# 768 columns of the expert input table read as dense panels, its sums picked by one-hot products

### Which function is being tuned?

```python
def peer_ffn(h, peer_wq, peer_keys, peer_u, peer_v):
    ...
    expert_idx = jnp.take_along_axis(cand_idx.reshape(T, PEER_HEADS, TOPK * TOPK), best_pos, axis=-1)
    g = jax.nn.softmax(best_s, axis=-1)
    ...
        u = peer_u[eb]
        a = jax.nn.gelu(jnp.einsum('td,tkd->tk', xb, u), approximate=False)
        return jnp.einsum('tk,tkd->td', wb * a, peer_v[eb])
...
    ffn = peer_ffn(h, peer_wq[l], peer_keys[l], peer_u[l], peer_v[l])
    h = layer_norm(ALPHA * h + ffn, ln2_g[l], ln2_b[l])
```

### Which lines change?

Columns 0 to 767 of `peer_u` are no longer gathered. They come as 128 dense panels (one for each i: 128 experts by 768 columns), TensorE multiplies each by all 256 tokens, and the sums for all 16,384 experts and 256 tokens stay on chip in `s_both` (128 KB in each partition). The gathered rows keep 1280 columns. Then 64 steps of four tokens each pick the sums that a token needs: a one-hot product over j, minus a far number wherever i is not the slot's, and a maximum over i. The rest of the dots runs beside these steps, one in each. Another 64 steps place the weights, over the places of the sums, with both token tiles in this second series. The dense part of `peer_v` is 896 columns (1104 before), the gathered part 1152 (944 before); gathers of v begin as soon as the dots are through. TensorE's own dots by turned rows are gone, and so is the old order of slots.

```diff
+UT = 6
+UD = UT * P
+UG = D - UD
+PANELS = 4
+DENSE_BANKS = (6, 7, 0, 1)
+PAIRS = NKEY // 2
+UROWS = 5
+DOTS_A_TOPK = 12
+EXP_AFTER = 5.2
...
-FD = 1104
...
+FD = 896
 GD = D - FD
...
+PICKS = NT * CHUNKS_T
+STEPS = 2 * PICKS
...
+FAR = 2.0 ** 30
...
             for i in range(NKEY):
+                j = i % PANELS
+                if i == 1:
+                    sp.wait_ge(S("qk_done"), NT * 4 + 1)
+                elif i >= PANELS:
+                    sp.wait_ge(S("up_used"), i - PANELS + 1)
+                set_apart(sp)
+                sp.dma_start(u_pan[j][:, :, :], u_panels[i]).then_inc(panel_in[j], 16)
+
+            for i in range(NKEY):
                 j = i % RAWS
                 if i == 0:
-                    sp.wait_ge(S("topk_done"), NT * PH)
-                elif i == 1:
-                    sp.wait_ge(S("ut_used"), len(pair_list) * BLOCKS)
+                    sp.wait_ge(S("up_used"), NKEY)
+                elif i == 2:
+                    sp.wait_ge(S("tile_opened"), NT)
                 elif i == 3:
-                    sp.wait_ge(S("dots_done"), 2 * PH * TOPK)
+                    sp.wait_ge(S("step_done"), STEPS)
                 elif i >= RAWS:
                     sp.wait_ge(S("panel_done"), i - RAWS + 1)
                 set_apart(sp)
-                sp.dma_start(v_raw[j][:, :], peer_v[i * P:(i + 1) * P, :]).then_inc(vr_in[j], 16)
+                sp.dma_start(v_raw[j][:, :], peer_v[i * P:(i + 1) * P, :]).then_inc(panel_in[j], 16)
...
+            def dense(i):
+
+                bank, at = DENSE_BANKS[i // 2 % 4], i % 2 * SEQ
+                pe.wait_ge(panel_in[i % PANELS], 16 * (i // PANELS + 1))
+                if i % 2 == 0 and i >= 8:
+                    pe.wait_ge(S("s_evac"), i // 2 - 3)
+                for kt in range(UT):
+                    last = mm(ps[:, bank, at:at + SEQ], u_pan[i % PANELS][:, kt, :], h1t[:, kt, :, :],
+                              kt == 0, kt == UT - 1)
+                last.then_inc(S("up_used"), 1)
+
+            def slots_turn(T):
...
+            def differences(s):
+                b = s % 2
+                if s == 1:
+                    pe.wait_ge(S("s_evac"), PAIRS)
+                elif 2 <= s < PICKS + 2:
+                    pe.wait_ge(S("far_ready"), s - 1)
+                elif s >= PICKS + 2:
+                    pe.wait_ge(S("squared"), s - 1)
+                    pe.wait_ge(S("ohc_ready"), s - PICKS - 1)
+                T, t0 = tile_of(s)
+                if t0 == 0:
+                    pe.wait_ge(S("slots_copied"), T + 1)
+                spread = iota_r[:, :].unsqueeze(1).to_broadcast([P, WB, P])
+                if s < PICKS:
+                    for q in range(WB):
+                        mm(ps[:, TURN_BANKS[b], q * P:(q + 1) * P],
+                           ident_b[:, t0 + q:t0 + q + 1].to_broadcast([P, P]), jb[:, T, :], True, True)
+                else:
+                    mm(ps[:, TURN_BANKS[b], :], ident_r[:, :],
+                       neg_ij[T][:, 1, t0:t0 + WB].unsqueeze(2).to_broadcast([P, WB, P]), True, False)
+                    mm(ps[:, TURN_BANKS[b], :], ident_r[:, :], spread, False, True)
+                mm(ps[:, KEY_BANKS[b], :], ident_r[:, :],
+                   neg_ij[T][:, 0, t0:t0 + WB].unsqueeze(2).to_broadcast([P, WB, P]), True, False)
+                mm(ps[:, KEY_BANKS[b], :], ident_r[:, :], spread, False, True).then_inc(S("diff_ready"), 1)
+            def pick(s):
+                T, t0 = tile_of(s)
+                bank = SUM_BANKS[s % 2]
+                pe.wait_ge(S("oh_ready"), s + 1)
+                pe.wait_ge(S("far_ready"), s + 1)
+                if s >= 2:
+                    pe.wait_ge(S("picked_done"), s - 1)
+                mm(ps[:, bank, :], neg_ident_r[:, :], far[s % OHR][:, :, :], True, False)
+                for q in range(WB):
+                    last = mm(ps[:, bank, q * P:(q + 1) * P], oh[s % OHR][:, q, :], tokens_of(T, t0 + q, 1),
+                              False, q == WB - 1)
+                last.then_inc(S("step_done"), 1)
+            def place(s):
+                bank = SUM_BANKS[s % 2]
+                pe.wait_ge(S("oh_ready"), s + 1)
+                pe.wait_ge(S("ohc_ready"), s - PICKS + 1)
+                if s < PICKS + 2:
+                    pe.wait_ge(S("picked_done"), s - 1)
+                else:
+                    pe.wait_ge(S("w_evac"), s - PICKS - 1)
+                for q in range(WB):
+                    last = mm(ps[:, bank, q * P:(q + 1) * P], oh[s % OHR][:, q, :], ohc[s % OHR][:, q, :], True, True)
+                last.then_inc(S("step_done"), 1)
...
+            def tile_open(T):
+                for kt in range(UT):
+                    mm(ps[:, 2 * T + kt // 4, kt % 4 * P:(kt % 4 + 1) * P], h1t[:, kt, T, :], alpha_i[:, :], kt % 4 == 0,
+                       False)
+                mm(ps[:, 2 * T + 1, UD - 512:FD - 512], alpha_i[:, :], h1[:, T, 0:FD - UD], False, False
+                   ).then_inc(S("tile_opened"), 1)
...
+            pe.wait_ge(S("late_consts"), 1)
+            for i in range(1, NKEY):
+                dense(i)
+                if i == SLOTS_AT[0]:
+                    slots_turn(0)
+            differences(0)
+            differences(1)
+            for s in range(STEPS):
+                if s + 2 < STEPS:
+                    differences(s + 2)
...
-                        last = mm(ps[:, 3 * T + n, 0:CW], wt_rows(T, i, 1)[:, 0, :], v_raw[i % RAWS][:, a:b], False,
+                        last = mm(ps[:, 2 * T + n, 0:b - a], w_rows(T, i, 1), v_raw[i % RAWS][:, a:b], False,
...
+            def sums_out(p):
+                act.wait_ge(S("up_used"), 2 * p + 2)
+                if p >= PAIRS - 2 * PH:
+                    act.wait_ge(S("topk_neg"), p - (PAIRS - 2 * PH) + 1)
+                A(s_both[:, :, 2 * p * P:(2 * p + 2) * P].rearrange("p a (i t) -> p i a t", t=P),
+                  ps[:, DENSE_BANKS[p % 4], :].rearrange("p (i a t) -> p i a t", i=2, a=NT), ACT.Copy
+                  ).then_inc(S("s_evac"), 1)
...
+            def square(s):
+                if s >= OHR:
+                    act.wait_ge(S("step_done"), s - OHR + 1)
+                act.wait_ge(S("diff_ready"), s + 1)
+                A(oh[s % OHR][:, :, :].rearrange("p q k -> p (q k)"), ps[:, TURN_BANKS[s % 2], :], ACT.Square,
+                  bias=neg_part[:, 0:1] if s < PICKS else 0.0).then_inc(S("squared"), 1)
+            def far_off(s):
+                A(far[s % OHR][:, :, :].rearrange("p q i -> p (q i)"), ps[:, KEY_BANKS[s % 2], :], ACT.Square,
+                  scale=FAR).then_inc(S("far_ready"), 1)
+            def units(s):
+                act.wait_ge(S("squared"), s + 1)
+                A(oh[s % OHR][:, :, :], oh[s % OHR][:, :, :], ACT.Relu, scale=-1.0, bias=1.0).then_inc(S("oh_ready"), 1)
+            def w_copy(s):
+                act.wait_ge(S("step_done"), s + 1)
+                T, t0 = tile_of(s)
+                A(tokens_of(T, t0, WB), ps[:, SUM_BANKS[s % 2], :].rearrange("p (q i) -> p q i", q=WB), ACT.Copy
+                  ).then_inc(S("w_evac"), 1)
...
+            def dot(n):
+                u, k = divmod(n, TOPK)
+                wait_row(dve, n)
+                if n >= 2:
+                    dve.wait_ge(S("dots_done"), n - 1)
+                T, at = u // PH, u % PH * TOPK + k
+                V.scalar_tensor_tensor(junk[:, n % 2, :], u_rows[n % UROWS][:, :], 1.0, h1[:, T, :],
+                                       ALU.mult, ALU.mult, accum_out=dots_all[:, T, at:at + 1]
+                                       ).then_inc(S("dots_done"), 1)
...
+            def picked_max(s):
+                dve.wait_ge(S("step_done"), s + 1)
+                T, t0 = tile_of(s)
+                V.tensor_reduce(picked[:, T, t0:t0 + WB], ps[:, SUM_BANKS[s % 2], :].rearrange("p (q i) -> p q i", q=WB),
+                                AX.X, ALU.max).then_inc(S("picked_done"), 1)
...
+            def scaled_units(s):
+                if s == PICKS or s == PICKS + CHUNKS_T:
+                    dve.wait_ge(S("coef_copied"), tile_of(s)[0] + 1)
+                dve.wait_ge(S("diff_ready"), s + 1)
+                dve.wait_ge(S("step_done"), s - OHR + 1)
+                T, t0 = tile_of(s)
+                V.scalar_tensor_tensor(ohc[s % OHR][:, :, :],
+                                       ps[:, KEY_BANKS[s % 2], :].rearrange("p (q i) -> p q i", q=WB), 0.0,
+                                       coef_t[:, T, t0:t0 + WB].unsqueeze(2).to_broadcast([P, WB, P]),
+                                       ALU.is_equal, ALU.mult).then_inc(S("ohc_ready"), 1)
...
+            topk(1, scores_of(1), {6 + n: next_dot for n in range(9)})
+            for u in range(2, 2 * PH):
+                topk(u, scores_of(u), {n + 1: next_dot for n in range(DOTS_A_TOPK)})
+            done = 9 + (2 * PH - 2) * DOTS_A_TOPK
+            for s in range(STEPS):
+                if PICKS <= s + 2 < STEPS:
+                    scaled_units(s + 2)
+                if s < PICKS:
```

(268 more changed lines are left out.)

334 lines of the change are left out of this document (77 added, 257 removed).

### What did one profiled run look like?

The page is one execution under the profiler, slowest core; times in us unless marked ns, Lnnn a source line. Parts: engine busy times, 40 slices in busy tenths (PEclk is TensorE's granted clock), DMA queues, the critical chain, the costliest instruction groups (busy, mean ns, idle before and its releaser), DMA issues.

```text
span 2329.4 us, 29993 instructions
## 1 busy us (share of the span) xinstructions
PE 2038.3 (88%) x10559; PEld 1658.9 (71%) x10559; DVE 1542.0 (66%) x2250; ACT 856.6 (37%) x1404; POOL 933.1 (40%) x560
## 2 busy tenths in 40 slices
PE   8999999999999999999996665445456999999995
PEld 8999999998888888888785554335445666666663
DVE  7444455554445555554898888999988766666667
ACT  6444434344444444445123332586867300000000
POOL 0000000000000000000778765888873488888874
PEclk9999999999999999999998887667567999999998
DMA  7555565556565655557999999999996599999996
GB/s 246 170 149 151 162 183 183 184 173 199 183 195 184 185 189 184 187 175 266 385 405 422 420 422 387 404 417 399 411 418 250 213 411 411 411 409 411 411 408 278
DMA packets 213886, 678.46 MB, mean 291 GB/s; under 512 B 14712, under 2 KB 64256, under 8 KB 180224
## 3 DMA queue, kind: packets, MB, share of 16 engines
q0 software_dynamic: 57664, 394.31, 41.6%
q1 hardware_dynamic: 156112, 282.75, 36.1%
HBM read 674.89 MB, written 2.11 MB: 291 GB/s over the span
## 4 chain that ended last, share of the span: by engine, by line
PE 48%; issue 20%; DMA 14%; POOL 11%; DVE 6%; ACT 0%; DVEq 0%; POOLq 0%; ACTq 0%
PE ps L510 47%; DMA u_rows<-in_peer_u,idx_all 11%; POOL v_rows L2075 7%; POOL u_rows L2062 4%; DMA v_rows<-in_v_gathered,idx_all 3%; DVE junk L1847 1%; DVE ohs L1880 1%; DVE h L1895 1%; PE ps L943 1%; DVE ohs L1877 0%; DVE oh_k L1764 0%; DVE ohv L1768 0%; PE ps L627 0%; DVE y L1970 0%; DVE st L1957 0%
## 5 line engine op out<-in xcount | busy, mean ns | idle before, releaser
L1430 DVE TENSOR_TENSOR lo<-raw,hi 128x1024 fp32r<-128x1024 f32 x344 | 420.1, 1225 | 473.4 <-ACT hi L1032 472.8
L2062 POOL DMA_INDIRECT u_rows<-in_peer_u,idx_all x256 | 517.6, 2022 | 163.0 <-issue 65.6
L1032 ACT ACTIVATE hi<-raw 128x1024 fp32r<-128x1024 f32 x348 | 368.4, 1059 | 539.9 <-PE ps L510 538.2
L1847 DVE SCALAR_TENSOR_TENSOR junk<-u_rows,h 128x2048 bf16<-128x2048 f32 x216 | 492.8, 2283 | 63.0 <-DMA u_rows<-in_peer_u,idx_all 62.2
L510 PE MATMUL ps<-v_raw,wt 128*128 128x368 f32 x1536 | 475.4, 472 | 1.8 <-DMA v_raw<-in_peer_v 1.7
L2075 POOL DMA_INDIRECT v_rows<-in_v_gathered,idx_all x256 | 392.7, 1534 | 146.2 <-issue 122.7
L1895 DVE SCALAR_TENSOR_TENSOR h<-v_rows,coef_all,h 128x944 f32<-128x944 f32 x256 | 307.7, 1202 | 176.6 <-DMA v_rows<-in_v_gathered,idx_all 175.6
L510 PEld LDWEIGHTS ps<-v_raw,wt 128*128 128x128 f32 x1536 | 291.7, 190 | 185.5 <-DMA v_raw<-in_peer_v 2.3
L510 PE MATMUL ps<-xh,hi 128*128 128x258 f32 (+2 forms) x1280 | 366.1, 286 | 0.0
L510 PE MATMUL ps<-xh,lo 128*128 128x258 f32 (+2 forms) x1280 | 363.8, 284 | 0.0
L510 PE MATMUL ps<-xl,hi 128*128 128x258 f32 (+2 forms) x1280 | 362.9, 284 | 0.0
(11 more groups left out here) (249 smaller groups left out, 2564.7 us busy)
## 6 DMA issues: line engine op xcount, KB each, us to landing
raw<-in_w_in SPq DMA_DIRECT2D x96, 1024.0 KB, 5.2
v_raw<-in_peer_v SPq DMA_DIRECT2D x128, 552.0 KB, 7.8
raw<-in_w_in SPq DMA_DIRECT2D x64, 256.0 KB, 3.2
raw<-in_w_in SPq DMA_DIRECT2D x32, 512.0 KB, 4.7
raw<-in_p_a SPq DMA_DIRECT2D x16, 1024.0 KB, 5.0
raw<-in_p_b SPq DMA_DIRECT2D x16, 1024.0 KB, 5.0
raw<-in_w_o SPq DMA_DIRECT2D x16, 1024.0 KB, 5.0
wq_raw<-in_peer_wq SPq DMA_DIRECT2D x16, 1024.0 KB, 9.8
```

Of the source, the lines that this page charges most:

```text
L1032: return nc.scalar.activation(o, i, f, **kw)
L1430: V.tensor_tensor(raw_lo[:, hh // 2, k4, :] if kept else lo[:, hh % SLOT_N, :, :], raw[:, hh // 2, k4, :], (kept_hi(hh) if kept else hi[:, ...
L1847: V.scalar_tensor_tensor(junk[:, n % 2, :], u_rows[row_slot(u, k)][:, :], 1.0, h1[:, u // PH, :], ALU.mult, ALU.mult, accum_out=dots[:, u ...
L2062: Q.indirect_dma_start(u_rows[slot][:, :], None, peer_u, bass.IndirectOffsetOnAxis(ap=idx_all[:, n:n + 1], axis=0)).then_inc(u_in[slot], 16)
```

### How long did it take before?

| | |
|---|---|
| time of the kernel, median of 3 runs | 2330.11 us (2327.04 to 2330.57) |
| span of the profiled execution | 2329.4 us |
| bytes moved by DMA | 678.46 MB, mean 291 GB/s |
| busy: TensorE, VectorE, ScalarE, GpSimd | 88%, 66%, 37%, 40% of the span |
| chain that ended last | PE 48%, issue 20%, DMA 14%, POOL 11%, DVE 6% |
| the last gathered row of u lands; the last weights are placed | 1776 us; near 1825 us |

### What did the forecast say?

DMA bytes were taken to bound the first and last stages, engine work the steps: 405 + 300 + 441 = 1146 us against 1178 before, 32 us less, so 2300 us, 8 times in 10 between 2250 and 2362.

### Faster or slower?

New time over old: 1.0123, so slower.

The kernel takes 2356.74 us (2356.13 to 2359.44), against 2330.22 us before: a ratio of 1.0123, 95% interval 1.0108 to 1.0137. It is slower by about 27 us where 30 us of gain were forecast.

The account below looks back on a forecast made before the run.

Parts of the forecast that it names:

- the old placing: Between u's gathers and the last stage before the change: a hole of some 45 us at 40 GB/s, placing weights.
- the last stage: Rows and panels of v: 181 MB, 441 us at 410 GB/s, where 196 MB took 478 us before.
- The first stage: Up to the router's end: 166 MB, about 405 us at 410 GB/s, against about 655 us for 268 MB before.
- The product that picks a sum: One-hot product in a step: four of two instructions each, 8 x 30.2/222 = 1.09 us of TensorE.
- a pick step: One of 128 steps on the path: about 2.1 us TensorE, 1.9 ScalarE, 2.2 VectorE, taken as 2.35 us with waits.
- TensorE's 331 us of panels: First stage: 128 panels at 2.6 us each, beginning after the last queries, held no tighter than the bytes.
- The steps as a sum: All 128 steps, between first and last stage: 300 us, with 79 dots and 46 rows of v beside them.
- The rival named in the forecast: Steps: TensorE at a granted clock near 0.70 makes the kernel slower; chance of slower 0.28, no separate chance.
- Its other half: Steps: unhidden engine chain, 3.0 us a step, 384 us in all, kernel about 2385 us; chance of slower 0.28.

### Why was the prediction wrong?

The forecast was 2300 us and the kernel took 2356.74 us, 1.2% slower than before instead of 1.3% faster.

By stages the forecast was a gain of 250 us while u is gathered, steps that cost 255 us more than the old placing, and a gain of 37 us in the last stage; the profiled executions show 203, 259 and 27. Two steps of it failed. The first stage, with 47 of these 61 us, is the greatest miss in size. The product that picks a sum was priced at little more than half of what it took, and a quicker placing hid that in the sum. Either is more than the 27 us that the change lost; the second alone was isolated by a run.

**The main cause: TensorE read the sums with a stride.** The forecast priced a one-hot product in the picks by the same instruction in the old placing, 0.136 us, on neighbouring numbers. In the picks its moving operand was every 128th float32 of the table of sums, 512 bytes apart, and it took 0.239 us; eight of them made a pick step 2.73 us long where 2.35 us were taken. With the same products on neighbouring numbers the instruction took 0.133 us, the step 2.11 us, and the kernel 2316.53 us, 0.4% quicker than before (it picks other sums, but does the same work). This one read thus costs about 38 us (64 steps of 0.62 us are 40), more than the 27 us that the change lost. The Trainium skill, "SBUF — State Buffer", section "Door 1: The DMA port swizzle (why `[64,N]` ≈ `[32,N]`)", says that SBUF is read in lines of 16 bytes and that a pattern which leaves the line at every element pays for it. By that rule, the trace agrees: here 0.239 us against 0.133 us. Only these two layouts were run.

**What bounds the end was seen only in part.** The forecast added stages by their bytes. The end was set by one train of 512 gathered rows: in a pick step a row passed each 2.73 us, in the last stage VectorE still had some 40 rows to add when TensorE's panels were done at 2272 us. That it is the rows and not TensorE was shown by taking 14 dots earlier: the panels then ended 9 us later and the kernel 12 us sooner. With the pick steps left out, and the dense sums unused, a row of that stretch took 1.94 us and the kernel 2307.07 us: picking costs 50 us beyond what the rows need anyway, and 38 of them are the stride.

**The first stage was mis-sized.** 405 us were forecast from 166 MB at 410 GB/s, with TensorE's 331 us of panels held to be no tighter, and it took 473 us. It was forecast to give 250 us and gave 203. That TensorE was no tighter is wrong: the panels begin when the last queries are done, and that moment, 105 us into the stage, was left out, though the trace of the kernel before has it; 105 + 331 us is past 405. The queries in the kernel before, and the panels after the change (shortest, median and longest ns, first and last start):

```profile
L510 PE MATMUL ps<-h1t,wq_raw x384: 379/379/483, 1114.5 to 1205.2; 128*128 128x256 f32 x192
L485 PE MATMUL ps<-h1t,u_pan x1536: 379/379/767, 1204.4 to 1550.4; 128*128 128x256 f32 x192
```

So the panels alone kept the stage to some 451 us, and the first pick began 22 us later, after VectorE's last search. On the side of the bytes, the stage ran at 369 GB/s on the mean, not 410, which over 473 us is worth some 47 us. 38 of these lie in its first 120 us, where 60 us went at 236 GB/s and 60 us at 324, against 371 and 407 in the kernel before. A part lies in the early order: dots were now taken only inside searches, VectorE stood 28.6 us for the next scores, and DMA fell to 181 GB/s there, where the kernel before moved 403. Dots put into that wait gave the kernel 12 us back. The rest, the late start of the panels and the last search, was read from the trace and not tried, so what bounds this stage stays open.

**The steps as a sum came out near because two errors met.** 300 us were forecast and 308 measured: the picks were 24 us longer and the placing 16 us shorter, 134/64 = 2.09 us a step.

**The last stage** was to take 441 us and took 391 + 66 = 457, since the 40 rows behind the panels ran at 337 GB/s. Here the bytes were right: 391 us at 407 GB/s and 66 us at 337 are 181 MB, as forecast. Against before it gave 27 us instead of 37.

**The rival named in the forecast**, a granted clock near 0.70 in the steps, did not come: the clock was 0.99 to 1.00 in them, the 2.4 GHz level, and TensorE was busy in 174 of 174 and 128 of 134 us. Its other half, a step of 3.0 us from a chain that isn't hidden, is near the 2.73 us in size, but the reason was one operand's stride: VectorE and ScalarE were waiting for TensorE.

With neighbouring reads and early dots together the kernel took 2306.26 us, 1.0% less than before, where 1.3% were forecast. The idea of fewer bytes thus held in its direction, in a kernel that picks other sums; a way to read neighbouring sums that also gives the right picks was not tried.

### What carries over to other kernels?

When a product is priced from a like one in the trace, check the layout of its moving operand as well as its size: the same instruction cost 0.14 us on neighbours and 0.24 us on a stride of 512 bytes. When work of an engine is held against a stage's bytes, add the time at which it can begin: 331 us of panels that start 105 us into a stage do not fit into 405 us. And follow the train of buffers that ends last: each pick step held one row for 2.73 us, with DMA at 236 GB/s, and some 40 rows were left when TensorE was done.

### What did the runs show of the hardware that was not expected?

- TensorE's float32 product of 128 columns took 0.239 us an instruction with its moving operand at a stride of 512 bytes, 0.133 us on neighbouring numbers, at the same granted clock (0.99).
- ScalarE's copy of 128x512 numbers out of PSUM took 1.07 us when it wrote them 512 bytes apart into the table; its copies of the same size into the same table, written in runs of 128 neighbours in the first stage, took 0.60 us. Alone this wasn't tried. ScalarE was busy for 128.68 of the 134 us of the placing, VectorE and TensorE for 128.41 and 127.99.
